# Moving the value product and the copies of V and of the latent queries to the head of each pass of an attention loop

## The edit

On TensorE the first unit's scores, with their waits, move from ahead of the value product and the transposes of the key weights to behind them. On VectorE the copy of V moves from behind unit 3's maximum to ahead of the small copies of the rotary queries (`QPE`), the first maximum moves behind those, and the copies of the latent queries move from behind unit 2's maximum to ahead of the first scaling.

```diff
                 if isinstance(p, int) and p == 0:
                     keys_product(p)
-                pe.wait_ge(qn_sb, p * 2 + 1)
-                pe.wait_ge(qr_sb, p * 2 + 1)
-                pe.wait_ge(k_sb, p * 2 + 1)
-                pe.wait_ge(kpe_raw, 1)
-                unit_scores(p, 0)
                 pe.wait_ge(o_sb, p * 2 + CREDIT)
                 pe.wait_ge(yt_sb, p + CREDIT)
                 for t in range(BLK):
...
                 ins.then_inc(uk_done, 1)
 
+                pe.wait_ge(qn_sb, p * 2 + 1)
+                pe.wait_ge(qr_sb, p * 2 + 1)
+                pe.wait_ge(k_sb, p * 2 + 1)
+                pe.wait_ge(kpe_raw, 1)
+                unit_scores(p, 0)
                 pe.wait_ge(qn_sb, p * 2 + 2)
...
                     tt(qT[64:96, h, :], tmpa[64:96, 0, :], tmpa[64:96, 1, :], ALU.add).then_inc(qr_sb, 1)
                     dve.wait_ge(qr_sb, p * 2 + (h + 1))
-                unit_max(p, 0)
+                dve.wait_ge(v_done, p + 1)
+                dve.tensor_copy(V[:, :, :].rearrange("p t n -> p (t n)"), bank45[:, 1, :]).then_inc(v_sb, 1)
                 for h in range(2):
                     dve.tensor_copy(QPE[0:ROPE, :].rearrange("p (t h) -> p t h", h=HEADS)[:, :, ds(p * 2 + h, 1)],
                                     qT[64:96, h, SEQ:N].unsqueeze(2)).then_inc(ql_sb, 1)
+                unit_max(p, 0)
                 unit_max(p, 1)
-
-                def latent_queries():
-                    dve.wait_ge(ql_done, p + 1)
-                    for h in range(2):
-                        dve.tensor_copy(QL[:, :, :].rearrange("p r (t h) -> p r t h", h=HEADS)[:, :, :, ds(p * 2 + h, 1)],
-                                        bank7[:, 2 * h * NS:(2 * h + 2) * NS].rearrange("p (r t o) -> p r t o", r=2, o=1))\
-                            .then_inc(ql_sb, 1)
-
+                dve.wait_ge(ql_done, p + 1)
+                for h in range(2):
+                    dve.tensor_copy(QL[:, :, :].rearrange("p r (t h) -> p r t h", h=HEADS)[:, :, :, ds(p * 2 + h, 1)],
+                                    bank7[:, 2 * h * NS:(2 * h + 2) * NS].rearrange("p (r t o) -> p r t o", r=2, o=1))\
+                        .then_inc(ql_sb, 1)
                 for u in range(8):
                     unit_scale(p, u)
                     if u + 2 < 8:
                         unit_max(p, u + 2)
-                    if u == 0:
-                        latent_queries()
-                    if u == 1:
-                        dve.wait_ge(v_done, p + 1)
-                        dve.tensor_copy(V[:, :, :].rearrange("p t n -> p (t n)"), bank45[:, 1, :]).then_inc(v_sb, 1)
```

## What the kernel has to compute

```python
q = (c_q @ w_q_up).reshape(B, L, N_HEADS, D_NOPE + D_ROPE)      # 16 heads, 64 + 32
q_pe = _apply_rope(q[..., D_NOPE:], cos[:, None, :], sin[:, None, :])
kv = (c_kv @ w_kv_up).reshape(B, L, N_HEADS, D_NOPE + D_V)
k_nope, v = kv[..., :D_NOPE], kv[..., D_NOPE:]
for blk in range(L // Q_BLOCK):                                  # 4 blocks of 128 rows
    s = (einsum('bqhn,bkhn->bhqk', q_nope[:, q0:q1], k_nope[:, :q1])
         + einsum('bqhd,bkd->bhqk', q_pe[:, q0:q1], k_pe[:, :q1])) * scale
    p = softmax(where(mask, s, -inf), axis=-1)
    outs.append(einsum('bhqk,bkhv->bqhv', p, v[:, :q1]))
# sampled tokens
q_lat = einsum('bqhn,rhn->bqhr', q_nope, w_uk)
```

## The kernel as it stood

| | |
|---|---|
| time, median of 3 | 1595.32 us (1593.25 to 1597.63) |
| time of the profiled execution | 1595.32 us |
| its span | 1593.5 us |
| mean granted TensorE clock | 0.977 |
| TensorE matmul busy | 1499.0 us (94%) |
| VectorE busy | 771.5 us (48%) |
| ScalarE busy | 604.8 us (38%) |
| GpSimd busy | 369.6 us (23%) |

### One profiled run, no edit

The page is one execution under the profiler, slowest core; times in us unless marked ns, Lnnn a source line. Parts: engine busy times, 40 slices in busy tenths (PEclk is TensorE's granted clock), DMA queues, the critical chain, the costliest instruction groups (busy, mean ns, idle before and its releaser), DMA issues.

```text
span 1593.5 us, 32114 instructions
## 1 busy us (share of the span) xinstructions
PE 1499.0 (94%) x11463; PEld 1417.0 (89%) x11463; DVE 771.5 (48%) x1226; ACT 604.8 (38%) x1085; POOL 369.6 (23%) x430
## 2 busy tenths in 40 slices
PE   5978998889999899999999998789999999999997
PEld 5966676688887899999999998779999999999997
DVE  3866656555553543442343454964444433343332
ACT  6344545475553333321133333342243311233233
POOL 0286776344310102200022142020012200022000
PEclk9999999999999999999999999899999999999998
DMA  7123233333433122322232465512222232222321
GB/s 177 24 60 86 85 91 102 111 97 92 116 91 116 54 80 81 91 80 81 77 85 87 166 160 161 194 31 83 79 80 79 79 93 79 80 79 80 92 67 60
DMA packets 245282, 147.62 MB, mean 93 GB/s; under 512 B 42071, under 2 KB 239614, under 8 KB 244190
## 3 DMA queue, kind: packets, MB, share of 16 engines
q1 hardware_dynamic: 237826, 138.35, 30.1%
q0 software_dynamic: 6704, 7.20, 1.8%
q10 hardware_dynamic: 684, 1.18, 0.2%
HBM read 128.42 MB, written 18.26 MB: 92 GB/s over the span
## 4 chain that ended last, share of the span: by engine, by line
PE 84%; DVE 9%; ACT 3%; issue 3%; DMA 1%; ACTq 0%; SPq 0%; DVEq 0%
PE bank L869 61%; PE bank L789 7%; PE bank L1127 3%; PE bank L1092 3%; PE bank L932 2%; PE bank L992 2%; PE bank L949 1%; DVE arena L2063 1%; PE bank L980 1%; DVE arena_parts L1858 1%; DVE tmpa L2061 1%; DVE tmpa L2060 1%; DVE tmpa L2352 1%; DVE arena L2379 1%; ACT arena L1388 1%
## 5 line engine op out<-in xcount | busy, mean ns | idle before, releaser
L869 PE MATMUL bank<-arena_parts,wR 128*128 128x288 f32 x4224 | 566.2, 295 | 6.7 <-ACT arena_parts L1465 3.7
L869 PEld LDWEIGHTS bank<-arena_parts,wR 128*128 128x128 f32 x4224 | 561.9, 188 | 8.9 <-issue 6.7
L869 PE MATMUL bank<-side_parts,wR 128*128 128x288 f32 x3360 | 447.2, 295 | 1.1 <-DVE tmpa L2424 1.1
L869 PEld LDWEIGHTS bank<-side_parts,wR 128*128 128x128 f32 x3360 | 445.4, 188 | 1.5 <-issue 1.3
L1872 DVE TENSOR_TENSOR wR<-wraw,wR 128x1024 fp32r<-128x1024 f32 x159 | 232.8, 1464 | 238.6 <-ACT wR L1451 237.2
L753 POOL TENSOR_TENSOR arena_parts<-sq,arena_parts 128x576 f32 x64 | 91.7, 1433 | 674.1 <-ACT arena_parts L1682 674.1
L1451 ACT ACTIVATE wR<-wraw 128x1024 fp32r<-128x1024 f32 x159 | 167.2, 1051 | 201.8 <-PE bank L869 187.4
L1388 ACT ACTIVATE arena<-bank 128x256 f32<-128x256 f32 (+9 forms) x223 | 95.7, 445 | 138.5 <-PE bank L789 89.2
L1679 ACT ACTIVATE tmpa<-bank 128x576 f32<-128x576 f32 x64 | 41.8, 653 | 195.1 <-PE bank L869 195.1
L2275 DVE TENSOR_TENSOR sq<-tmpa 128x576 f32<-128x576 f32 x64 | 48.5, 758 | 126.9 <-ACT tmpa L1679 126.9
L2203 DVE TENSOR_TENSOR kpR<-bank,rstd 128x576 f32<-128x576 f32 x32 | 24.2, 758 | 127.9 <-PE bank L869 127.9
(11 more groups left out here) (301 smaller groups left out, 1616.5 us busy)
## 6 DMA issues: line engine op xcount, KB each, us to landing
wraw<-in_mlp_w SPq DMA_DIRECT2D x128, 512.0 KB, 4.1
side<-in_cache_ckv SPq DMA_DIRECT2D x128, 128.0 KB, 2.1
wraw<-in_ssm_w_glu SPq DMA_DIRECT2D x16, 512.0 KB, 4.0
s_state_to_out<-side SPq DMA_DIRECT2D x16, 256.0 KB, 2.5
s_in_to_state<-yblk SPq DMA_DIRECT2D x8, 512.0 KB, 2.6
s_in_to_out<-side SPq DMA_DIRECT2D x64, 64.0 KB
wraw<-in_mla_w_o SPq DMA_DIRECT2D x8, 512.0 KB, 5.2
side<-s_in_to_state SPq DMA_DIRECT2D x2, 2048.0 KB, 13.0
```

What stands on the lines that cost most here:

```text
L869: return pe.matmul(bank[:, a, 0:HALF], wR[:, s, wp, k, :], tokens(k, xp)[:, a * HALF:(a + 1) * HALF], start=(first and j == 0), stop=(last ...
```

## Measured

Change in run time: +0.68%.

The changed kernel takes 1605.51 us (median of 5, 1603.01 to 1607.44) against 1595.17 us (median of 5) for the kernel before: 1.0068 times as long, with a 95% interval of 1.0052 to 1.0084. That is 10.3 us slower. All 30 executions of it that were timed lie between 1599.2 and 1610.2 us. In the profiled execution the span is 1603.6 us against 1593.5 us.

The account below looks back on a forecast made before the run. It took VectorE to set the second scores' start and TensorE to be nearly dense from the third scaling to the pass's end. Eight passes at 0.1 to 0.3 us gave 1 to 2.5 us less: 1594 us, range 1589.5 to 1599 us.

Parts of the forecast that it names:

- this half is worth nothing: TensorE, head of each pass: value product and transposes ahead of the first scores; VectorE sets the second scores' start; 0 us.
- the VectorE copies: VectorE, softmax chain: copies of V and latent queries fill a 0.87 us wait; third scaling about 0.3 us earlier.
- its 7.8 us as all of TensorE's waits for scalings: TensorE, scaling waits in the profiled loop stretch: said to be only 7.8 us in all.
- The counter-case: VectorE, softmax chain: 1.25 us of copies not absorbed, each link 0.8 us later, 1602 us; chance of slower 0.12.

## Looking back

### Why the prediction was wrong

The prediction was 1594 us, no measurable difference, with a range to 1599 us. The kernel took 1605.51 us, 0.68% longer.

**The main cause.** TensorE's granted clock falls to 0.50 (1.2 GHz) at the head of more passes of the attention loop (five of seven, where it was two), and stays there for 10 us. Each such fall costs 3.0 us: 30.36 us for such a pass against 27.37 us for one at 1.00. It happens because the 2.0 us value product was taken from between two waits on VectorE. Before, TensorE stood 0.2 to 0.75 us (in one pass 1.2 us), worked for about 2.8 us, stood 0.3 us. Now it works first and stands 0.8 to 1.7 us in one piece, at the start of a stretch where its work is thin anyway (in a pass at full clock it is busy 3.51 of 5 us around this wait and 6.89 of the next 7 us). With that move alone the kernel took 1606.11 us in the median of ten executions, three of which ran at 1591 us. With the move of the VectorE copies alone it took 1594.51 us, as before. With six otherwise useless products in the joined gap of the changed kernel the clock held in all passes but the first and it took 1591.27 us, 0.9962 times the kernel before. With four such products further on, ahead of the first transposes, and the joined gap left open, it took 1593.74 us with fewer and shorter falls. So it is the idle time of the whole head of the pass that counts, the joined gap most. What exactly tips the clock stays open: in the changed kernel a gap of the same 0.81 us was followed by a fall in three passes and by none in two.

The Trainium skill, page "TensorE: Matmul & The Clock Gate", section "A second HAM failure mode: psum-queue depth-cycling", tells of a kernel whose tensor engine "micro-idles between MM groups frequently enough" for the clock gate to swing between its two levels. By that rule the trace agrees: the clock here goes between 1.00 and 0.50, and a wait of 0.81 to 1.66 us between short groups of products ends 1.0 to 2.0 us ahead of each fall behind the first pass of the changed kernel.

**The step that failed: "this half is worth nothing".** The prediction argued that both orders of TensorE lie under VectorE's rotation of the second head, so that the second scores start no later. The timing part was right: in passes at full clock the stretch from a pass's query products to its latent queries, less the addition in it that varies, is 9.6 us in the new order and 9.7 us in the old one. But the prediction summed durations as measured and had no term for the clock, which is the same as putting it at nothing: it counted idle time only by its amount on the critical path, not by where it lies. In its place the runs showed some 12 us for this half alone when the clock falls (1606.11 against 1594.43 us). The trace of before already had a pass of 29.65 us at clock 0.88 between passes of 27.6 us at 1.00. That 2 us difference within one kernel was the sign that this loop stands at the edge of a fall.

**Right in mechanism: the VectorE copies.** The prediction said that the copies of V and of the latent queries, put into VectorE's idle time, would bring each pass 0.1 to 0.3 us, since the fourth maximum comes later but the third scaling earlier. So it is in a pass at full clock. The third scaling starts 4.16 us after the pass's first latent-query instruction before (at 155.96 us) and 3.86 us after it in the changed kernel (at 185.81 us). First before, then after:

```profile
160.12 0.48 DVE L2051 TENSOR_SCALAR side<-bank,stat 128x256 f32<-128x256 f32 x1
```

```profile
189.67 0.48 DVE L2051 TENSOR_SCALAR side<-bank,stat 128x256 f32<-128x256 f32 x1
```

From the latent queries to the next query products it is 16.29 to 16.38 us with these copies moved and 16.62 to 16.67 us without, whichever order TensorE has. At full clock, with products in the idle time of both kernels, a pass takes 27.41 us in the new order and 27.68 us in the old: 0.27 us. With the copies moved alone the total didn't change (1594.51 us): behind the first pass the last addition of the first head's rotation, 1.18 to 1.30 us in passes at full clock before, then took 1.43 to 1.65 us, and that took the gain back. The prediction had no term for this. One of its readings was short, too: its 7.8 us as all of TensorE's waits for scalings left out 2.9 us for those in the third buffer, the very ones that the move took away. That changes nothing in its sum.

**The counter-case named the wrong road.** The prediction's slower case, 1602 us, came nearer to the measured time, but by the copies delaying each link of the softmax chain by 0.8 us. There is no such delay: with the copies moved alone the kernel took 1594.51 us, level with the 1594.43 us before. So that this case came nearer was luck.

**The first pass.** It grows too, from 28.15 to 30.77 us between its latent queries and those of the second. TensorE waits for VectorE there in either order, 6.31 us in one piece before, now 4.11 and 2.38 us:

```profile
86.56 1.95 PE L1004 MATMUL bank<-arena 128*128 128x128 f32 x16
...
93.05 0.77 PE L932 MATMUL bank<-arena 96*128 96x128 f32 x2 [4.11 <-issue]
...
96.31 0.76 PE L932 MATMUL bank<-arena 96*128 96x128 f32 x2 [2.38 <-issue]
```

The clock is at 0.50 after the long wait in both. What follows differs, first after, then before:

```profile
92.00:98.00 6.00, 2.56 (x10) 0.50 0.33 84
98.00:108.00 10.00, 9.89 (x30) 0.50 0.23 61
```

```profile
92.00:98.00 6.00, 5.02 (x23) 0.50 0.00 0
98.00:108.00 10.00, 8.30 (x56) 1.00 0.58 152
```

Before, the value product came behind the wait and filled the slow stretch (5.02 us busy of 6), and from 98 us on the clock was 1.00. Now that product is spent ahead of the wait, thin work follows (2.56 us of 6), and the clock stays at 0.50 for 10 us more. With ten added products per pass, six of them in the second of these waits, the clock was back from 98 us on here too, and the pass took 27.40 us:

```profile
98.08:125.48 27.40, 26.52 (x210) 1.00 0.24 68
```

### What to carry to other kernels

Before moving dense TensorE work, cut the trace into the loop's passes and look at the granted clock of each: if some passes of one loop already run at half clock, the loop is at the edge, and where the idle time lies counts as much as how much there is. Here dense work between two waits, or right behind a long one, kept the clock up or brought it back, and moving it ahead of the waits cost some 10 us, where the whole change was forecast to gain 2.5 us at most. A cheap test of whether the clock or the chain is at fault is to put useless products into the gap: if added work makes the kernel faster and the granted clock of the passes goes up with it, it was the clock.

### What the runs showed of the hardware that was not expected

Whether the clock falls is not fixed by the program: with the first scores moved behind the value product and nothing else changed, the kernel ran in 1590.8 to 1591.7 us three times and in 1601.5 to 1611.4 us seven times. The whole change ran in 1599.2 to 1610.2 us in all of 30 executions; why none of them was fast stays open. A single execution of such a kernel says little.

The last addition of the first head's rotation took 0.75 us in some passes and up to 1.77 us in others of the kernel before. It was long where GpSimd's products ran beside it, as here in the changed kernel:

```profile
149.63 1.42 POOL L691 TENSOR_TENSOR side<-side 128x576 f32<-128x576 f32 x1 [0.45 <-POOL side L670]
150.06 1.60 DVE L2063 TENSOR_TENSOR arena<-tmpa 32x576 f32<-32x576 f32 x1
151.01 1.92 POOL L692 TENSOR_TENSOR side<-side 128x576 f32<-128x576 f32 x1
```

In a pass of the kernel with only the scores moved on TensorE, where GpSimd had ended its products by 214.94 us, the same addition at 216.63 us took 0.75 us and GpSimd's second product 1.44 us. The Trainium skill, page "SBUF — State Buffer", section "Who interferes with whom", says that a VectorE instruction with two SBUF inputs contends with a GpSimd instruction that reads SBUF. The trace agrees, with 1.60 us against 0.75 us. This hangs on when GpSimd starts, and makes the joined gap on TensorE 1.66 us long in place of 0.81 us. With only the scores moved the gap was 0.81 us in the passes in front of the falls and the clock fell all the same, so this is not what causes the loss.
